# The first two value tiles opened together, and six accumulator banks with semaphores of their own for the tiles of own rows

## The chip, the cores and the metric

One Trainium2 chip; the program runs on all 8 cores, each of which computes one block of 128 prompt rows and one sample of 4 rows. The metric is the device time of the slowest core in microseconds. There is no exchange between the cores: each computes what it needs of the earlier rows by itself.

## The reference, cut to what matters

Two layers, then a last norm. Layer 0 is a pooling mixer, layer 1 forgetting attention; both start with an RMSNorm, and both add their result to `x`.

```
for i in (0, 1):
    h = rms_norm(x, norm_g[i])                 # x * rsqrt(mean(x*x) + eps) * g
    x = x + (pool_mixer(h) if i == 0 else fox(h))
y = rms_norm(x, final_norm)

# fox: q, k, v, z, f = split(h @ w_in);  logf = log_sigmoid(f + b_f)
# p = softmax(q.k / sqrt(d) + c[t] - c[s]), c = cumsum(logf);  o = p @ v
# result = (o * silu(z)) @ w_out
```

K, V and f are needed for all 1024 prompt rows and the 4 sample rows; q, z and the last product only for a core's own 132 rows. The sample also attends to 32 pages of cached K and V.

## The kernel before, in words

**Numbers.** Every product is made of float32r operands cut in a high and a low part: high x high, high x low and low x high. For an activation, ScalarE writes `h_hi` (line 645) and VectorE writes `h_lo` = x*g - h_hi (`norm_low`, line 1190). For a weight chunk of 128x1024, SyncE loads it (line 490), ScalarE casts the high part (`high`, line 638), and GpSimd (line 547) or, for each third chunk of the stage in question, VectorE (`low`, line 1318) subtracts for the low part. GpSimd also sums the squares of `x` over the eight channel tiles (line 554).

**Accumulators.** PSUM has eight banks. Banks 0 to 2 are half 0, banks 3 to 5 half 1; `aux` (6) and `b7` (7) serve small products. `product_tiles` gives every tile of a product one half in turn. `tile_start` on TensorE waits until the half's last tile has been read (`tile_free`), the last matmul of a tile raises `tile_done`, and VectorE raises `tile_free` after reading it (`freed`).

**From layer 0 to layer 1.** The last products of layer 0 are eight tiles (o,3,2,0..3) and (o,3,3,0..3), 18 matmuls each; VectorE adds each to one channel tile of `x` (`add_out`, line 1298), which lets ScalarE write `h_hi` and the square of that channel tile. In the last four of them VectorE does one `norm_low` after each `add_out`, and four more afterwards.

**Value tiles.** Then come three value tiles of quarter 0 (`value_tile`, lines 870 to 872): tile j holds rows 384j to 384j+383 in three banks, 272 columns wide (256 of V and 16 of f). For each channel tile k there are nine matmuls: for three row blocks h_hi x w_hi, h_hi x w_lo, h_lo x w_hi. The first tile waits for `h_lo` of channel tile k before those of k (line 1000). After the first tile, `norm_sum` (line 842) sums the squares over the channels, VectorE and ScalarE turn them into the factor `r`, and `norm_spread` (line 850), after k = 1 of the second tile, spreads `r` over the partitions. VectorE reads r in `norm_row`, then the tiles in `value_out`.

**Own tiles.** 16 tiles of own rows follow, q0 to q7 and g0 to g7 (g is the gate z): 16 matmuls of 264 columns each (line 823), one bank each, but each takes a whole half by turns. VectorE reads each tile (lines 1468 to 1470; 1483 to 1485), and in between does: `low` of the chunk three tiles on after q2, q5, g0 and g3; `forget_ratio` after q3; the scaling of q after q7; `forget_rows` after g0; `sample_queries` (18 small copies, lines 1444 and 1446) after g4. The weight chunks go through six slots; a slot is loaded again when TensorE has done the tile that used it. The last product of the kernel, w0 to w7, has the same kind of tile.

**Afterwards.** The value tiles of quarters 1 to 3, with the products for the sample's cached keys between them, the K tiles, the attention, the w tiles, the last norm.

## Time and profile before

| | us |
|---|---|
| median of 3 runs (1080.92 to 1081.43) | 1081.39 |
| the profiled execution, its own time | 1083.24 |
| its span, slowest core (core 1) | 1081.4 |
| spans of the eight cores | 1071.8 to 1081.4 |
| PE busy | 1019.6 (94%) |
| VectorE busy | 566.2 (52%) |
| GpSimd busy | 331.6 (31%) |
| ScalarE busy | 204.4 (19%) |

The span runs from the first to the last instruction of a core; the execution's own time lies 1.8 us above it. A matmul's start is measured, its end is modelled, so consecutive matmuls overlap in the rows, and the pitch between starts is what counts. The granted clock of TensorE is 1.00 at 2.4 GHz and 0.50 at 1.2 GHz.

### The profile page before, as it was taken

What the parts mean: (1) busy time and instruction counts of PE and PEld (TensorE: products, weight loads), DVE (VectorE), ACT (ScalarE), POOL (GpSimd) and SP (SyncE); (2) the same over time, 40 slices, a digit from 0 to 9 for tenths busy, and PEclk for the clock granted to TensorE, in tenths of its full rate; (3) what the DMA queues carried; (4) which work ended last, traced back from release to release, by engine and by line L of the source; (5) the groups of instructions that cost most, each with busy time, mean ns of one, the idle gap of its engine ahead of it and who ended that gap; (6) DMA issues with size and microseconds to landing.
All of it is one profiled execution on the core that took longest, in us unless ns stands there. A gap on an engine that the chain in (4) does not pass through costs nothing.

```text
span 1081.4 us, 16222 instructions; the slowest of 8 cores (1071.8 to 1081.4 us)
## 1 busy us (share of the span) xinstructions
PE 1019.6 (94%) x7258; PEld 964.0 (89%) x7258; DVE 566.2 (52%) x794; ACT 204.4 (19%) x258; POOL 331.6 (31%) x185
## 2 busy tenths in 40 slices
PE   5989999999999999999999999987899999999987
PEld 4889999999999999999999999887799998885556
DVE  5896335482326583336693337456566530014675
ACT  5301101102110102111001117134100011003542
POOL 6611213212213213122113126345355514422221
PEclk9999999999999999999999999697999999999999
DMA  8002111112121012121011122064176633558210
GB/s 256 30 30 68 40 41 58 50 30 69 31 59 59 30 31 67 30 75 43 30 49 49 30 71 69 1 193 159 51 248 225 226 111 125 188 173 224 71 40 21
DMA packets 29023, 93.29 MB, mean 86 GB/s; under 512 B 3413, under 2 KB 5749, under 8 KB 28794
## 3 DMA queue, kind: packets, MB, share of 16 engines
q1 hardware_dynamic: 19194, 58.22, 17.4%
q0 software_dynamic: 9328, 33.84, 10.1%
q8 instruction: 57, 0.93, 0.4%
q10 hardware_dynamic: 432, 0.19, 0.1%
q14 instruction: 12, 0.10, 0.0%
HBM read 90.04 MB, written 2.20 MB: 85 GB/s over the span
## 4 chain that ended last, share of the span: by engine, by line
PE 81%; DVE 12%; issue 1%; DMA 1%; ACT 1%; DVEq 0%
PE ps L794 61%; PE ps L870 3%; PE ps L871 3%; PE ps L872 3%; PE ps L823 3%; PE ps L1023 2%; DVE hl L1190 2%; PE ps L929 2%; PE ps L906 2%; DVE pp_nm L1586 1%; PE ps L1066 1%; PE ps L1031 1%; DVE x L1298 1%; DMA w_raw<-in_weights 1%; DVE t L1260 1%
## 5 line engine op out<-in xcount | busy, mean ns | idle before, releaser
L547 POOL TENSOR_TENSOR w_lo<-w_raw,w_hi 128x1024 fp32r<-128x1024 f32 (+2 forms) x98 | 223.0, 2284 | 602.2 <-ACT w_hi L638 602.0
L794 PE MATMUL ps<-hl,w_hi 128*128 128x344 f32 (+1 forms) x1920 | 359.8, 323 | 18.9 <-DVE hl L1190 13.4
L794 PEld LDWEIGHTS ps<-hl,w_hi 128*128 128x128 f32 x1920 | 311.9, 189 | 31.1 <-issue 28.0
L794 PE MATMUL ps<-hl,w_lo 128*128 128x344 f32 (+1 forms) x960 | 204.0, 320 | 0.4 <-issue 0.4
L638 ACT CAST w_hi<-w_raw 128x1024 fp32r<-128x1024 f32 (+2 forms) x105 | 101.6, 974 | 467.4 <-DMA w_raw<-in_weights 467.3
L794 PEld LDWEIGHTS ps<-hl,w_lo 128*128 128x128 f32 x960 | 161.3, 188 | 0.8 <-issue 0.8
L1298 DVE TENSOR_TENSOR x<-x,ps 128x1032 f32<-128x1032 f32 x64 | 78.6, 1229 | 71.8 <-PE ps L794 71.4
L870 PE MATMUL ps<-w_hi,hl 128*128 128x256 f32 (+1 forms) x288 | 85.6, 297 | 5.0 <-DVE hl L1190 4.6
L871 PE MATMUL ps<-w_lo,hl 128*128 128x256 f32 (+1 forms) x288 | 84.1, 292 | 0.0
L872 PE MATMUL ps<-w_hi,hl 128*128 128x256 f32 (+1 forms) x288 | 83.9, 291 | 0.0
L794 PE MATMUL ps<-y_hi,w_hi 128*128 128x344 f32 (+1 forms) x384 | 81.2, 320 | 2.5 <-DVE t L1285 1.6
L794 PE MATMUL ps<-y_lo,w_hi 128*128 128x344 f32 (+1 forms) x384 | 81.1, 320 | 0.0
L794 PE MATMUL ps<-y_hi,w_lo 128*128 128x344 f32 (+1 forms) x384 | 81.0, 319 | 0.0
L1279 DVE TENSOR_TENSOR t<-ps,r_bc 128x1032 f32<-128x1032 f32 x16 | 19.7, 1232 | 93.7 <-PE ps L794 93.7
L794 PEld LDWEIGHTS ps<-y_hi,w_hi 128*128 128x128 f32 x384 | 63.7, 188 | 3.3 <-issue 1.8
L794 PEld LDWEIGHTS ps<-y_hi,w_lo 128*128 128x128 f32 x384 | 64.1, 188 | 0.0
L794 PEld LDWEIGHTS ps<-y_lo,w_hi 128*128 128x128 f32 x384 | 63.9, 188 | 0.0
L870 PEld LDWEIGHTS ps<-w_hi,hl 128*128 128x128 f32 x288 | 56.7, 197 | 7.6 <-issue 4.7
L679 ACT ACTIVATE t<-t 128x1032 f32<-128x1032 f32 x16 | 17.1, 1068 | 240.4 <-DVE t L1279 240.4
L872 PEld LDWEIGHTS ps<-w_hi,hl 128*128 128x128 f32 x288 | 56.9, 198 | 0.0
L871 PEld LDWEIGHTS ps<-w_lo,hl 128*128 128x128 f32 x288 | 56.8, 197 | 0.0
L1285 DVE SCALAR_TENSOR_TENSOR t<-ps,par,t 128x1032 f32<-128x1032 f32 x16 | 20.7, 1293 | 68.4 <-PE ps L794 68.4
(222 smaller groups left out, 1277.9 us busy)
## 6 DMA issues: line engine op xcount, KB each, us to landing
w_raw<-in_weights SPq DMA_DIRECT2D x86, 512.0 KB, 6.0
x<-in_x_t SPq DMA_DIRECT2D x8, 516.0 KB, 13.9
w_raw<-in_weights SPq DMA_DIRECT2D x16, 256.0 KB
s_sb<-decay SPq DMA_DIRECT2D x1, 1024.0 KB, 8.9
w_raw<-in_weights SPq DMA_DIRECT2D x2, 408.0 KB
out_k<-k_all SPq DMA_DIRECT2D x1, 528.0 KB, 20.6
out_y<-out_g SPq DMA_DIRECT2D x2, 264.0 KB, 2.2
k_raw<-in_cache_k,k_idx POOLq DMA_INDIRECT x32
```

Of the source, the lines that this page charges most:

```text
L547: nc.gpsimd.tensor_tensor(w_lo[s][:, 0:width], w_raw[s][:, 0:width], w_hi[s][:, 0:width].bitcast(F32), ALU.subtract).then_inc(pool_wl, 1)
L638: nc.scalar.copy(w_hi[s][:, 0:width], w_raw[s][:, 0:width]).then_inc(act_wh, 1)
L794: mm = nc.tensor.matmul(out, w, a[b], start=first and i == 0, stop=last and i == 2)
L823: mm = nc.tensor.matmul(ps[:, 3 * half, 0:2 * OWN].rearrange("p (h t) -> p h t", h=2), w[:, c], both(k), start=k == 0 and w is w_hi[s], st ...
L870: nc.tensor.matmul(out, high, w_hi[s][:, c], start=k == 0, stop=False)
L871: nc.tensor.matmul(out, high, w_lo[s][:, c], start=False, stop=False)
L872: mm = nc.tensor.matmul(out, low, w_hi[s][:, c], start=False, stop=k == KT - 1)
L906: mm = nc.tensor.matmul(b7[32 * cg:32 * cg + 32, PAGE * hh:PAGE * hh + PAGE], q_bd[:, i, :], kt[:, i, :], start=j == 0, stop=j == 3, tile_ ...
L929: mm = nc.tensor.matmul(b7[32 * j:32 * j + 16, 0:256], turned_rows(p // 8)[:, p % 4, c:c + 4, :].rearrange("p c q -> p (c q)"), v_pg[PAGE_ ...
L1023: nc.tensor.matmul(ps[:, score_bank(r) + b, :], q_t[rows, f, 0:P], k_all[rows, f, 512 * b:512 * b + 512], start=True, stop=False, tile_pos ...
L1190: V.scalar_tensor_tensor(h_lo[:, k, :], x[:, k, :], par[:, W_G + KT * n + k:W_G + KT * n + k + 1], h_hi[:, k, :].bitcast(F32), ALU.mult, A ...
L1298: freed(V.tensor_tensor(row, row, half_ps(TILE[key][0]), ALU.add), key)
```

## The change

- `first_values` takes the place of the first two value tiles. It opens both halves first, then does for tile 0 and tile 1 all products of `h_hi` (k = 0 to 7, with w_hi and w_lo), then `norm_sum`, then for tile 0 and tile 1 the products of `h_lo`. `norm_spread` follows the second tile, and its last 8 columns lie beside tile 1; VectorE does `norm_row` after `value_out` of tile 0.
- VectorE does the four early `norm_low` after `add_out` of (o,3,2,2), (o,3,2,3), (o,3,3,0) and (o,3,3,1): two tiles earlier than before.
- The cast and the low part of the third value chunk come one channel tile earlier on ScalarE and GpSimd.
- The q, g and w tiles leave the turns of the halves. They get one bank each of the six, in rotation, and the semaphores `own_done` and `own_free`: a tile waits for the one six before it. Tiles 0 and 3 of them wait for value tiles 1 and 2 of quarter 0, and the two tiles after the g tiles wait for the own tiles in their half.

```diff
--- before.py
+++ after.py
@@ -201,7 +201,9 @@
             if c[1:] == (1, 1):
                 keys.insert(1, ("ft",))
         else:
-            keys = [c]
+            keys = [c] if c[0] not in OWN_KINDS else []
+            if c[0] in OWN_KINDS:
+                last_of[c] = c
         last_of.setdefault(c, keys[-1] if keys else None)
         for key in keys:
             half = sum(count) % 2
@@ -210,7 +212,15 @@
     return where, last_of
 
 
+OWN_KINDS = "qgw"
 TILE, LAST_TILE = product_tiles()
+OWN_TILE = {c: n for n, c in enumerate(c for c in CH if c[0] in OWN_KINDS)}
+OWN_BANKS = 6
+
+
+def own_bank(key):
+
+    return (3 * TILE["v", 0, "t", 1][0] + OWN_TILE[key]) % OWN_BANKS
 
 
 def build(nc, x_t, state_t, weights, small_w, b_forget, consts, pad, cache_k, cache_v, cache_logf, pages, pages_gu,
@@ -398,6 +408,7 @@
         act_wh, dve_wl, pool_wl = sem("act_wh"), sem("dve_wl"), sem("pool_wl")
         tile_done = [sem("tile_done0"), sem("tile_done1")]
         tile_free = [sem("tile_free0"), sem("tile_free1")]
+        own_done, own_free = sem("own_done"), sem("own_free")
 
         act_h, act_sq, pool_sq, dve_h, dve_v, act_r, dve_r = (
             sem(n) for n in ("act_h", "act_sq", "pool_sq", "dve_h", "dve_v", "act_r", "dve_r"))
@@ -427,11 +438,17 @@
 
         def wait_done(eng, key):
 
-            eng.wait_ge(tile_done[TILE[key][0]], TILE[key][1] + 1)
+            if key in OWN_TILE:
+                eng.wait_ge(own_done, OWN_TILE[key] + 1)
+            else:
+                eng.wait_ge(tile_done[TILE[key][0]], TILE[key][1] + 1)
 
         def wait_out(eng, key):
 
-            eng.wait_ge(tile_free[TILE[key][0]], TILE[key][1] + 1)
+            if key in OWN_TILE:
+                eng.wait_ge(own_free, OWN_TILE[key] + 1)
+            else:
+                eng.wait_ge(tile_free[TILE[key][0]], TILE[key][1] + 1)
 
         def wait_low(eng, n):
 
@@ -566,10 +583,9 @@
             for k in range(1, 4):
                 square_sum(1, k)
             low(N_MIX + 1)
-            for k in range(4, 6):
-                square_sum(1, k)
+            square_sum(1, 4)
             low(N_MIX + 2)
-            for k in range(6, KT):
+            for k in range(5, KT):
                 square_sum(1, k)
 
             k_rows = cache_k[0].rearrange("n k h d -> (n k) (h d)")
@@ -681,7 +697,7 @@
                     for k in range(4):
                         norm_tile(1, k)
             for k in range(4, KT):
-                if k == 6:
+                if k == 5:
                     high(N_MIX + 2)
                 norm_tile(1, k)
             root(1)
@@ -785,7 +801,17 @@
                 if n:
 
                     pe.wait_ge(tile_free[half], n)
+                if key in (("v", 1, "t", 0), ("ft",)):
+                    own = [m for c, m in OWN_TILE.items() if c[0] != "w" and own_bank(c) // 3 == half]
+                    pe.wait_ge(own_free, max(own) + 1)
                 return half
+
+            def own_start(key):
+                n = OWN_TILE[key]
+                if n in (0, 3):
+                    wait_out(pe, ("v", 0, "t", 1 + n // 3))
+                if n >= OWN_BANKS:
+                    pe.wait_ge(own_free, n - OWN_BANKS + 1)
 
             def three(outs, w_high, w_low, high, low, first, last):
 
@@ -816,19 +842,19 @@
 
             def own_part(key, n, both, ks):
 
-                half, s = TILE[key][0], SLOT[n]
+                s = SLOT[n]
                 for k in ks:
                     c = slice(P * k, P * k + P)
                     for w in (w_hi[s], w_lo[s]):
-                        mm = nc.tensor.matmul(ps[:, 3 * half, 0:2 * OWN].rearrange("p (h t) -> p h t", h=2), w[:, c], both(k),
+                        mm = nc.tensor.matmul(ps[:, own_bank(key), 0:2 * OWN].rearrange("p (h t) -> p h t", h=2), w[:, c], both(k),
                                               start=k == 0 and w is w_hi[s], stop=k == KT - 1 and w is w_lo[s])
                     if k == KT - 1:
-                        mm.then_inc(tile_done[half], 1)
+                        mm.then_inc(own_done, 1)
 
             own_rows = hl[:, 0:HL].rearrange("p (h t) -> p h t", h=2)
 
             def own_tile(key, n, both):
-                tile_start(key)
+                own_start(key)
                 own_part(key, n, both, range(KT))
 
             def blocks():
@@ -851,7 +877,7 @@
                                           start=True, stop=True)
                 mm.then_inc(pe_rb, 1)
 
-            def value_tile(q, j, ready=None, then=None):
+            def value_tile(q, j):
 
                 half, width = tile_start(("v", q, "t", j)), VALUE_WIDTH[q]
                 for k in range(KT):
@@ -859,8 +885,6 @@
                     s = SLOT[CH_AT[c]]
                     if at == 0:
                         wait_low(pe, CH_AT[c])
-                    if ready:
-                        ready(k)
                     c = slice(width * at, width * at + width)
                     for i in range(3):
                         first = T * k + P * (3 * j + i)
@@ -870,11 +894,39 @@
                         nc.tensor.matmul(out, high, w_hi[s][:, c], start=k == 0, stop=False)
                         nc.tensor.matmul(out, high, w_lo[s][:, c], start=False, stop=False)
                         mm = nc.tensor.matmul(out, low, w_hi[s][:, c], start=False, stop=k == KT - 1)
-                    if then and k == 1:
-                        then()
                     if (q, j) == (0, 2) and k + 1 in (VALUE_ROWS[0][0], VALUE_ROWS[0][0] + VALUE_ROWS[0][1]):
                         mm.then_inc(pe_v, 1)
                 mm.then_inc(tile_done[half], 1)
+
+            def first_values():
+
+                halves = [tile_start(("v", 0, "t", j)) for j in range(2)]
+                width = VALUE_WIDTH[0]
+                for low in range(2):
+                    for j, half in enumerate(halves):
+                        for k in range(KT):
+                            c, at = value_chunk(0, k)
+                            s = SLOT[CH_AT[c]]
+                            if low:
+                                pe.wait_ge(dve_h, KT + k + 1)
+                            elif j == 0:
+                                if at == 0:
+                                    wait_low(pe, CH_AT[c])
+                                pe.wait_ge(act_h, KT + k + 1)
+                            c = slice(width * at, width * at + width)
+                            for i in range(3):
+                                first = T * k + P * (3 * j + i)
+                                out = ps[:, 3 * half + i, 0:width]
+                                if low:
+                                    mm = nc.tensor.matmul(out, hl[:, KT * T + first:KT * T + first + P], w_hi[s][:, c],
+                                                          start=False, stop=k == KT - 1)
+                                else:
+                                    nc.tensor.matmul(out, hl[:, first:first + P], w_hi[s][:, c], start=k == 0, stop=False)
+                                    nc.tensor.matmul(out, hl[:, first:first + P], w_lo[s][:, c], start=False, stop=False)
+                        if low:
+                            mm.then_inc(tile_done[half], 1)
+                    if not low:
+                        norm_sum(1)
 
             def sample_decay_rows():
                 pe.wait_ge(dve_cs, 1)
@@ -997,9 +1049,8 @@
                         row_tile(c + (j,), n, y_hi, y_lo, 2, lambda k: pe.wait_ge(dve_y, 4 * g + 2 * (i // 2) + k + 1),
                                  P * j, 512)
                 elif c == ("v", 0, 0):
-                    value_tile(g, 0, ready=lambda k: pe.wait_ge(dve_h, KT + k + 1))
-                    norm_sum(1)
-                    value_tile(g, 1, then=lambda: norm_spread(1, ("v", 0, "t", 0)))
+                    first_values()
+                    norm_spread(1, ("v", 0, "t", 1))
                     value_tile(g, 2)
                 elif kind == "v" and g and i == 0:
                     for j in range(3):
@@ -1149,7 +1200,7 @@
                 key, n = ("w", 0, j), CH_AT["w", 0, j]
                 if 0 in ks:
                     wait_low(pe, n)
-                    tile_start(key)
+                    own_start(key)
                 own_part(key, n, lambda k: y_own[:, k, :, :], ks)
 
 
@@ -1179,7 +1230,7 @@
                 dve.wait_ge(dve_c, chain[0])
 
             def freed(ins, key):
-                ins.then_inc(tile_free[TILE[key][0]], 1)
+                ins.then_inc(own_free if key in OWN_TILE else tile_free[TILE[key][0]], 1)
 
             def taken(key):
 
@@ -1357,8 +1408,10 @@
                 elif i < 2 or g == NG - 1:
                     for j in range(4):
                         add_out(c, j)
-                        if c == ("o", NG - 1, 3):
-                            norm_low(1, j)
+                        if c == ("o", NG - 1, 2) and j >= 2:
+                            norm_low(1, j - 2)
+                        if c == ("o", NG - 1, 3) and j < 2:
+                            norm_low(1, 2 + j)
             for k in range(4, KT):
                 norm_low(1, k)
 
@@ -1449,13 +1502,13 @@
 
             V.tensor_copy(own_x[:, :, :], x[:, :, SEQ - P:SEQ + NQ]).then_inc(dve_own, 1)
             norm_factor(1)
-            norm_row(1, ("v", 0, "t", 0))
             dve.wait_ge(ld_bf, 16)
             link(V.memset(lf[0][:, TT, :], 0.0))
             dve.wait_ge(dve_own, 1)
             r_own = r_bc[:, SEQ - P:SEQ + NQ]
 
             value_out(0, 0)
+            norm_row(1, ("v", 0, "t", 1))
             value_out(0, 1)
             low(CH_AT["q", 0, 2])
             value_out(0, 2)
@@ -1464,7 +1517,7 @@
             for f in range(KT):
                 key = ("q", 0, f)
                 wait_done(dve, key)
-                src = ps[:, 3 * TILE[key][0], 0:2 * OWN]
+                src = ps[:, own_bank(key), 0:2 * OWN]
                 V.tensor_copy(q_t[:, f, :], src[:, 0:OWN]).then_inc(dve_q, 1)
                 dve.wait_ge(dve_q, f + 1)
                 freed(V.tensor_tensor(q_t[:, f, :], q_t[:, f, :], src[:, OWN:2 * OWN], ALU.add), key)
@@ -1479,7 +1532,7 @@
             for f in range(KT):
                 key = ("g", 0, f)
                 wait_done(dve, key)
-                src = ps[:, 3 * TILE[key][0], 0:2 * OWN]
+                src = ps[:, own_bank(key), 0:2 * OWN]
                 link(V.tensor_copy(z_t[:, f, :], src[:, 0:OWN]))
                 link(V.tensor_tensor(z_t[:, f, :], z_t[:, f, :], src[:, OWN:2 * OWN], ALU.add))
                 freed(V.tensor_tensor(z_t[:, f, :], z_t[:, f, :], r_own, ALU.mult), key)
@@ -1676,7 +1729,7 @@
             for j in range(KT):
                 key = ("w", 0, j)
                 wait_done(dve, key)
-                src = ps[:, 3 * TILE[key][0], 0:2 * OWN]
+                src = ps[:, own_bank(key), 0:2 * OWN]
                 link(V.tensor_tensor(own_x[:, j, :], own_x[:, j, :], src[:, 0:OWN], ALU.add))
                 freed(V.tensor_tensor(own_x[:, j, :], own_x[:, j, :], src[:, OWN:2 * OWN], ALU.add), key)
                 if j:
```

## Rows read from the trace of the kernel before

**Rows 1.** Cores: span, mean granted clock.

```profile
core 1: 1081.4 us, clock 0.980
core 2: 1080.4 us, clock 0.979
```

**Rows 2.** Windows, core 1: stretch, busy us of each engine (instructions), granted clock, DMA share.

```profile
45.00:640.00 595.00, 587.04 (x3720) 585.79 (x3719) 310.86 (x394) 71.13 (x76) 129.12 (x59) 1.00 0.15 46
...
669.60:714.60 45.00, 40.38 (x255) 39.06 (x254) 22.14 (x27) 9.70 (x11) 17.89 (x7) 0.77 0.12 35
714.60:769.00 54.40, 39.05 (x261) 38.05 (x260) 39.47 (x79) 22.18 (x28) 27.38 (x11) 0.84 0.52 166
769.00:860.00 91.00, 89.98 (x1034) 86.86 (x1034) 57.55 (x91) 5.47 (x6) 46.83 (x40) 1.00 0.62 201
```

**Rows 3.** Waits of PE, core 1: total us, times, longest.

```profile
PE ps L823 <- DVE z_t L1485: 10.1, 3, 5.3
PE ps L823 <- DVE q_t L1470: 5.2, 2, 4.4
```

**Rows 4.** Timeline of PE, value tiles: start, length, group, [idle before].

```profile
675.31 0.36 PE L870 MATMUL ps<-w_hi,hl 128*128 128x272 f32 x1 [2.05 <-DVE hl L1190]
...
688.49 3.53 PE L842 MATMUL ps<-ones,sq_sum 128*128 128x1 f32 x18
691.95 0.59 PE L870 MATMUL ps<-w_hi,hl 128*128 128x272 f32 x1
...
696.19 2.53 PE L850 MATMUL ps<-con,r_col 128*128 128x128 f32 x18
698.66 0.39 PE L870 MATMUL ps<-w_hi,hl 128*128 128x272 f32 x1
...
714.58 0.28 PE L823 MATMUL ps<-hl,w_hi 128*128 128x264 f32 x1
```

**Rows 5.** Timeline of PE, sums of squares of the first layer.

```profile
39.83 1.97 PE L842 MATMUL ps<-ones,sq_sum 128*128 128x1 f32 x18
```

**Rows 6.** Timelines of VectorE and GpSimd before the value tiles; line 1190.

```profile
661.32 1.23 DVE L1298 TENSOR_TENSOR x<-x,ps 128x1032 f32<-128x1032 f32 x1 [1.59 <-PE ps L794]
662.47 3.04 DVE L1190 SCALAR_TENSOR_TENSOR hl<-x,par,hl 128x1032 fp32r<-128x1032 f32 x1
...
661.96 2.45 POOL L554 TENSOR_TENSOR sq_sum<-sq_sum,sq 128x1032 f32<-128x1032 f32 x1 [0.22 <-ACT sq L649]
...
L1190 DVE SCALAR_TENSOR_TENSOR hl<-x,par,hl x16: 1281/3218/3464, 11.0 to 684.0; 128x1032 fp32r<-128x1032 f32 x16
```

**Rows 7.** Timeline of PE, own tiles.

```profile
732.10 0.56 PE L823 MATMUL ps<-hl,w_hi 128*128 128x264 f32 x1 [4.39 <-DVE q_t L1470]
...
737.74 0.29 PE L823 MATMUL ps<-hl,w_lo 128*128 128x264 f32 x1
...
768.72 0.28 PE L870 MATMUL ps<-w_hi,hl 128*128 128x256 f32 x1
```

**Rows 8.** Timeline of VectorE, own tiles.

```profile
722.65 1.90 DVE L1318 TENSOR_TENSOR w_lo<-w_raw,w_hi 128x1024 fp32r<-128x1024 f32 x1 [0.19 <-ACT w_hi L638]
...
741.73 3.43 DVE L1318 TENSOR_TENSOR w_lo<-w_raw,w_hi 128x1024 fp32r<-128x1024 f32 x1
...
758.60 5.14 DVE L1444 COPY q_bd<-q_t 32x32 f32<-32x32 f32 x16
...
765.67 0.30 DVE L1485 TENSOR_TENSOR z_t<-z_t,r_bc 128x132 f32<-128x132 f32 x1
```

**Rows 9.** Waits of VectorE, 714.6 to 766 us.

```profile
DVE q_t L1468 <- PE ps L823: 6.4, 3, 2.4
...
DVE z_t L1483 <- PE ps L823: 3.5, 2, 3.2
```

**Rows 10.** Core 2: line 870 (durations, first and last start), and its timeline of PE.

```profile
L870 PE MATMUL ps<-w_hi,hl x288: 276/282/597, 671.7 to 860.1; 128*128 128x256 f32 x108, 128*128 128x272 f32 x36
...
766.53 0.42 PE L870 MATMUL ps<-w_hi,hl 128*128 128x256 f32 x1
```

## The prediction

> **What bounds the kernel now.** I read the cores first: core 1 ends last, core 2 is 1.0 us behind it, so both have to be forecast [rows 1]. Then the windows of core 1: from 45 to 640 us PE is busy 587 of 595 us at a granted clock of 1.00, and from 769 to 860 us 90 of 91 [rows 2]. TensorE is the bound there, and the change takes no matmul away. Two stretches are different. The value tiles (669.6 to 714.6, 45.0 us) and the own tiles (714.6 to 768.7, 54.1 us) run with PE idle for 4.6 and some 15 us, at clocks of 0.77 and 0.84 [rows 2]. Both edits lie there. The waits name the cause in the own tiles: 15.3 us on VectorE's reading of the tile two before [rows 3]. In the value tiles the timeline shows a wait of 2.05 us for `h_lo`, and the matmuls up to 696 us then run at the low level, 1.2 GHz: 18 of them take 4.24 us (691.95 to 696.19), 0.236 each, where after 698.66 the remaining 126 take 15.92 us, 0.126 each, at 2.4 GHz [rows 4].
>
> **First part: value tiles.** Nothing is removed but waiting. The three tiles stay 216 matmuls, 216 x 0.126 = 27.3 us at the full clock. `norm_sum` took 3.53 us at 1.2 GHz [rows 4] and 1.97 in the first layer at 2.4 GHz [rows 5]; `norm_spread` 2.53 at 0.89 [rows 4], I take 2.2. That is 31.5 us.
>
> The order change has a price in front of it. `first_values` opens both halves, so it waits for the last `add_out` (x tile 7), and four `norm_low` now stand before that. VectorE's period in this phase is 1.23 us of `add_out` and 1.59 of waiting, 2.82 per tile, TensorE's pace [rows 6]. `norm_low` takes 1.28 us at best and 3.22 in the median: it ran 3.04 us from 662.47, ending 1.1 us after the GpSimd sum that ended at 664.41, so it waits for the GpSimd operation in progress [rows 6]. With the add of (o,3,2,2) at 661.32 - 2 x 2.82 = 655.7, four pairs of add and low and two adds end at 655.7 + 4 x (1.23 + L) + 2.46. With L = 1.28 VectorE is not late and TensorE's pace decides: last add at about 671.1. With L = 3.22 the last one is at 676.0. The low starts after an add that reads only one operand in SBUF, so 1.2 of GpSimd's 2.45 us are over by then: L = 1.2 + 1.1 = 2.3, which gives 672.3. I take 672.6, 3.0 us later than the 669.6 of before, in several TensorE waits of 0.3 to 1.3 us. The high products of both tiles (96) then last until 684.7. GpSimd has a low and three sums left at 672.5, each 2.45 at most and behind a `norm_low` of 1.1: done at 685.2, so `norm_sum` waits 0.5 us. The casts and low parts of the value chunks come one tile earlier and are ready at about 675, where they are used at 677: nothing. By 685 all `h_lo` are there, and the six microseconds of low products hide the way to `r`. Own tiles begin at 672.6 + 31.5 + 0.5 = 704.6 instead of 714.6: **10.0 us** on core 1. On core 2 the same 35.0 us stand after its 671.7 [rows 10]: 706.7.
>
> **Second part: own tiles.** At full clock 16 x 16 matmuls at 0.122 (0.126 x 264/272) are 31.3 us. Six banks don't give that, as they don't take away the other tie: the low parts for q5, g0, g3 and g6 are VectorE's, each behind the reading of the tile three before. So TensorE gets ahead of VectorE by two tiles more at most, and VectorE's own queue becomes the bound. Its length: from 714.6 until g6 is read at 765.97 [rows 8] are 51.4 us, of which it waited for TensorE 6.4 + 3.5 us [rows 9]. The first of the three q waits, 1.9 us, stays, as the low of q5 behind it waited for ScalarE, which casts as soon as the chunk has landed [rows 8]. That leaves 51.4 - 9.9 + 1.9 = 43.4. Some of the rest is blocking by GpSimd, which falls by chance: a low took 1.90 and another 3.43 us, where it has nothing to do for more than 1.2 [rows 8]. If half of some 8 us of that goes it is 39.5; I take 42. Value tile (1,0) needs g6 read (half 1). TensorE is through with g7 by about 36, for g6 can't start before g3 is read and its low made, at some 32. So a new wait of 5 to 6 us stands before (1,0), behind `sample_queries` (5.14 us for 16 copies [rows 8]). A wait of 4.39 us was followed by 5.64 us at the low level (732.10 to 737.74), where 25 matmuls at 0.122 take 3.1 [rows 7]: 2.5 us to pay. Own stage with it: 44.5 instead of 54.1 us, **9.6 us** on core 1 [rows 7].
>
> The semaphores and the extra waits add only sequencer work: nothing, as each replaces one. Uncovered, a wait for another engine costs about 0.2 us (0.22 and 0.19 us between ScalarE's end and the waiting operation [rows 6, 8]), 16 of them 3.2 us at most. Weight loads hang on TensorE's done, not on the reading, so they come earlier with it. The w tiles at the end had no wait on a bank: nothing.
>
> **Sum.** Core 1: 1081.4 - 19.6 = 1061.8. Core 2: its (1,0) starts at 706.7 + 44.5 = 751.2 instead of 766.5 [rows 10]: 1080.4 - 15.3 = 1065.1, now the slowest. The profiled execution (1083.24) would go to 1083.2 - 16.3 = 1066.9, the median, 1.85 us below it, to 1065.1.
>
> **A rule against it.** From 45 to 640 us the tiles alternate between two sets of three banks, and the clock stays 1.00 [rows 2]. The Trainium skill, TensorE: Matmul & The Clock Gate, section A second HAM failure mode: psum-queue depth-cycling, says that a kernel which cycled through PSUM banks each iteration made TensorE micro-idle between groups, so often that its clock swung between the two levels. By it the own tiles, now on six banks, might run at 1.2 GHz.
>
> **Rivals.**
> (a) *The low clock comes back in the value tiles.* The small waits before 672.6 add up to 3 us, and before, 2.05 us [rows 4] began a spell that lasted until 697. For it: more idle time in front. Against: each wait is shorter, and no `h_lo` wait follows. Before, the last low began at 684.0 [rows 6], TensorE didn't wait from then on, and 12 us later, at 696, the clock was still low [rows 4]; so some 52 matmuls at 0.11 us more, 5.7 us: 1071.
> (b) *Own tiles at 1.2 GHz throughout,* the rule above. 16 tiles x 3.6 us = 58 instead of 44.5, as VectorE then waits again: 13 us less gained, 1078. The trace speaks against it.
> (c) *VectorE's queue is shorter* (39.5) and no low clock follows: 5 us more, 1060.
> (d) *Given back later.* The value tiles that follow run with VectorE and GpSimd half busy and the cached keys fetched beside them [rows 2]; if these can't start earlier, or the own tiles' weights come late, half of the second part is lost: 1070.
> (e) *Slower.* The clock is low from the waits for the last adds to the end of value tile 2: 216 x 0.10 + 1.6 + 1 = 24 us against 16.3 gained: 1089. It decides from about 160 low-level matmuls on; before there were some 55.
> (f) *The edit doesn't loosen anything,* since the low parts tie TensorE to VectorE as before: only the first part, 1073.
>
> **How the numbers follow.** Forecast 0.61; (a) 0.14, (b) 0.03, (c) 0.07, (d) 0.07, (e) 0.03, (f) 0.04. All but (e) are faster; 0.01 is left for an even result. A measurement of this kernel can tell about 0.2% (2 us) from no change. Bounds of the forecast: VectorE's queue 39.5 to 43.4, last add 671.1 to 676.0, hence 1061 to 1070; with (a), (c) and (d) 1059 to 1073.5.
>
> **What would show it.** In the profile after: high products of both tiles from about 672.6 without a gap, `norm_sum` near 2.0 us, no `h_lo` wait, own tiles from 704 to 707; in them waits of 1 to 2 us on VectorE's low parts (line 1318), not on a bank; one wait of 5 us before value tile (1,0), on line 1485, with some 25 matmuls at 1.2 GHz behind it; (1,0) at 749 to 751 on cores 1 and 2. It is wrong if the first value matmul comes after 676, if the clock in the value tiles is under 0.9, or if the distance from (1,0) to the end is longer than before (312.7 us on core 1).

## The result, and the profile after

The median fell from 1081.41 us (1080.92 to 1083.18) to **1072.26 us** (1069.16 to 1072.47), four runs each: a ratio of 0.9888, 95% interval 0.9867 to 0.991. That is 9.2 us less, where the forecast had 16.3 less. In some executions of the kernels of this document the cores of one die or of both run at a lower granted clock and take longer; ratios here are of the others alone, medians and ranges in us of all. The profiled execution of after took 1069.16 us; its span is 1067.3, against 1081.4 [rows 1], 14.1 us less.

First the cores of after: span and mean granted clock. The order has turned. Core 1, the last before, is now the first to end, and the four cores of one die are the last four.

```profile
core 1: 1058.1 us, clock 0.994
core 2: 1058.8 us, clock 0.992
...
core 4: 1067.3 us, clock 0.989
...
die 0 (median of its cores): 1060.5 us, clock 0.991
die 1 (median of its cores): 1066.2 us, clock 0.989
```

Next the windows of core 1 in after, with the columns of [rows 2].

```profile
672.60:704.00 31.40, 31.40 (x252) 31.21 (x253) 18.90 (x24) 8.67 (x10) 16.88 (x7) 1.00 0.18 66
704.00:748.00 44.00, 32.82 (x258) 31.61 (x257) 40.27 (x79) 20.80 (x26) 27.62 (x11) 0.97 0.67 203
748.00:860.00 112.00, 111.59 (x1266) 108.28 (x1267) 67.20 (x111) 7.35 (x10) 51.86 (x46) 0.98 0.61 196
```

The value tiles last 31.4 us instead of 45.0, TensorE is busy in all of them, and the clock is 1.00 instead of 0.77. The own tiles last 44.0 instead of 54.4 at 0.97 instead of 0.84 (0.90 to 0.97 over the eight cores), and VectorE is busy 40.3 of those 44: that is the bound there now. Last, TensorE's timeline of core 1 where the stages meet, as in [rows 4, 7].

```profile
672.57 0.36 PE L924 MATMUL ps<-w_hi,hl 128*128 128x272 f32 x1 [1.37 <-issue]
...
684.70 1.96 PE L868 MATMUL ps<-ones,sq_sum 128*128 128x1 f32 x18
686.60 6.27 PE L921 MATMUL ps<-w_hi,hl 128*128 128x272 f32 x48
692.70 2.26 PE L876 MATMUL ps<-con,r_col 128*128 128x128 f32 x18
...
704.04 0.28 PE L849 MATMUL ps<-hl,w_hi 128*128 128x264 f32 x1
...
748.02 0.55 PE L894 MATMUL ps<-w_hi,hl 128*128 128x256 f32 x1 [7.39 <-DVE z_t L1538]
...
752.00 0.28 PE L894 MATMUL ps<-w_hi,hl 128*128 128x256 f32 x1
```

`norm_sum` takes 1.96 us (3.53 before), `norm_spread` 2.26 (2.53), and no wait for `h_lo` is left. A wait of 7.39 us stands before value tile (1,0), and 18 matmuls behind it run at the low level, 1.2 GHz: 3.98 us, where at the pitch after 752.00 they would take 2.1.

The stages of all eight cores, read from the start of their first matmul, as means in us over one profiled execution of each kernel (the experiments follow below). The last column is the slowest core's span.

| kernel | first value matmul | value tiles | own tiles | (1,0) to first w matmul | rest | mean end | last end |
|---|---|---|---|---|---|---|---|
| before | 671.2 | 42.5 | 51.7 | 288.1 | 23.3 | 1076.8 | 1081.4 |
| after | 674.7 | 31.5 | 44.3 | 289.7 | 23.2 | 1063.3 | 1067.3 |
| values only | 674.9 | 31.5 | 50.4 | 288.2 | 23.3 | 1068.4 | 1072.3 |
| own only | 671.5 | 42.3 | 45.3 | 289.9 | 23.2 | 1072.2 | 1079.1 |
| queries late | 674.3 | 31.5 | 40.5 | 289.3 | 23.3 | 1058.9 | 1061.8 |
| lows late | 674.7 | 33.0 | 45.7 | 290.0 | 23.2 | 1066.6 | 1071.7 |
| open each | 672.8 | 33.1 | 46.0 | 289.6 | 23.2 | 1064.7 | 1071.1 |
| lead of two | 674.8 | 31.5 | 51.2 | 288.1 | 23.3 | 1068.8 | 1075.5 |
| GpSimd lows | 674.7 | 31.5 | 47.6 | 290.3 | 23.2 | 1067.2 | 1072.8 |
| pages late | 674.8 | 31.5 | 46.5 | 289.4 | 23.2 | 1065.3 | 1070.2 |
| forget late | 674.3 | 31.5 | 37.5 | 289.6 | 23.2 | 1056.1 | 1062.2 |
| all | 673.1 | 32.7 | 37.1 | 289.5 | 23.3 | 1055.7 | 1058.2 |

So in these two executions the mean core gained 13.5 us: +3.5 at the start of the value tiles, -11.0 in them, -7.4 in the own tiles, +1.6 behind them.

### The profile page after: what moved, and what is told of

It reads as the page before. It is cut to its first block, busy times and chain, and to the rows that moved or that the text cites. A ratio compares the mean times of both kernels' runs of the same rounds, so it can differ in the third digit from the quotient of the medians.

```text
span 1067.3 us, 16218 instructions; the slowest of 8 cores (1058.1 to 1067.3 us)
## 1 busy us (share of the span) xinstructions
PE 1011.0 (95%) x7258; PEld 955.1 (89%) x7258; DVE 571.4 (54%) x794; ACT 204.1 (19%) x258; POOL 334.9 (31%) x185
## 3 DMA queue, kind: packets, MB, share of 16 engines
q0 software_dynamic: 9328, 33.84, 10.5%
## 4 chain that ended last, share of the span: by engine, by line
PE 79%; DVE 12%; DMA 1%; issue 1%; ACT 1%; POOL 1%; DVEq 0%
PE ps L820 61%; PE ps L894 2%; PE ps L895 2%; PE ps L896 2%; PE ps L1074 2%; PE ps L849 2%; PE ps L981 2%; PE ps L958 1%; DVE pp_nm L1639 1%; DMA k_raw<-in_cache_k,k_idx 1%; DVE x L1349 1%; PE ps L1117 1%; PE ps L1082 1%; DVE hl L1241 1%; DVE po_lo L1323 1%
## 5 line engine op out<-in xcount | busy, mean ns | idle before, releaser
L564 POOL TENSOR_TENSOR w_lo<-w_raw,w_hi 128x1024 fp32r<-128x1024 f32 (+2 forms) x98 | 225.8, 2314 | 584.5 <-ACT w_hi L654 584.5
L894 PE MATMUL ps<-w_hi,hl 128*128 128x256 f32 (+1 forms) x240 | 69.6, 290 | 7.8 <-DVE z_t L1538 7.4
L895 PE MATMUL ps<-w_lo,hl 128*128 128x256 f32 (+1 forms) x240 | 68.7, 286 | 0.0
L896 PE MATMUL ps<-w_hi,hl 128*128 128x256 f32 (+1 forms) x240 | 68.4, 285 | 0.0
L1604 DVE TENSOR_TENSOR k_all<-ps,r_bc 128x1032 f32<-128x1032 f32 x8 | 9.8, 1228 | 85.4 <-PE ps L820 85.4
L894 PEld LDWEIGHTS ps<-w_hi,hl 128*128 128x128 f32 x240 | 46.4, 193 | 9.3 <-issue 8.8
L1241 DVE SCALAR_TENSOR_TENSOR hl<-x,par,hl 128x1032 fp32r<-128x1032 f32 x16 | 46.0, 2918 | 5.7 <-ACT hl L661 5.7
```

The costliest lines, as they stand in the source:

```text
L564: nc.gpsimd.tensor_tensor(w_lo[s][:, 0:width], w_raw[s][:, 0:width], w_hi[s][:, 0:width].bitcast(F32), ALU.subtract).then_inc(pool_wl, 1)
L894: nc.tensor.matmul(out, high, w_hi[s][:, c], start=k == 0, stop=False)
L895: nc.tensor.matmul(out, high, w_lo[s][:, c], start=False, stop=False)
L896: mm = nc.tensor.matmul(out, low, w_hi[s][:, c], start=False, stop=k == KT - 1)
L1241: V.scalar_tensor_tensor(h_lo[:, k, :], x[:, k, :], par[:, W_G + KT * n + k:W_G + KT * n + k + 1], h_hi[:, k, :].bitcast(F32), ALU.mult, A ...
```

## The experiments

The theory tested is the prediction's: two separate stages, the first bound by the order of the operands, the second by VectorE's queue once the banks are loose. Each expectation names its rival. The first four ran together, with the kernel before at 1082.48 us; the next four with it at 1084.33; the last two with it at 1087.83.

**1. Values only.** The kernel before, with the first part of the change alone (the diff cut to its main lines, here and in 2).

```diff
-                    value_tile(g, 0, ready=lambda k: pe.wait_ge(dve_h, KT + k + 1))
-                    norm_sum(1)
-                    value_tile(g, 1, then=lambda: norm_spread(1, ("v", 0, "t", 0)))
+                    first_values()
+                    norm_spread(1, ("v", 0, "t", 1))
```

> The kernel before with the value tiles of the change alone; own tiles take turns on the two halves as before. Theory 1 (the two parts gain by themselves and add up; what the slowest core lost of it came later): value tiles start some 3.5 us later on each core and last 31.5 us instead of 39 to 45, own tiles last 50 to 54 us as before; the end of a core comes 7 to 8 us earlier in the mean, the ratio is 0.993 to 0.995. Theory 2 (the late opening of both halves eats the first part): ratio 0.997 or above.

**2. Own only.** The second part alone.

```diff
-                half, s = TILE[key][0], SLOT[n]
+                s = SLOT[n]
...
-                tile_start(key)
+                own_start(key)
```

> The change without its first part: value tiles and the early low parts as before, own tiles on six banks. Theory 1: value tiles 39 to 45 us as before, own tiles 44 to 45 us instead of 48 to 54, so 7 us earlier in the mean; the stretch from value tile (1,0) on 1.5 us longer, as it starts at the low clock; ratio 0.994 to 0.996. Theory 2 (own tiles carry the gain alone): ratio 0.990 or below. Theory 3 (the six banks lengthen the stretch that follows by 3 to 5 us, by when the gathers of keys start): that stretch is 292 us on the die that ends last and above its length in the first kernel of this call.

Measured: values only 1075.34 us, ratio 0.9938 (0.9921 to 0.9955); own only 1078.46, ratio 0.9951 (0.9933 to 0.9969). The shortfalls from 1 are 0.0062 and 0.0049, 0.0111 together, and the whole change has 0.0112. **The parts add up**, and neither pays the other. In the table each part moves its own stage alone: value tiles 31.5 with the first and 42.3 without, own tiles 45.3 with the second and 50.4 without. The rival that the rotation loosens nothing falls. The third theory of the second expectation is borne out in part: on the die that ends last the stretch behind (1,0) is 292.3 us in the mean, against 289.9 in experiment 1. Up to the first product of the sample's keys it is 1.6 us longer, which is the low clock; the other 0.8 stays open.

**3. Queries late.** `sample_queries` goes behind the last own tile on VectorE.

```diff
                 if f == 0:
                     forget_rows()
-                if f == 4:
-                    sample_queries()
+            sample_queries()
             mask_rows()
```

> The change, with the 18 copies of sample_queries after g7 has been read instead of after g4. Theory A (the 7.7 us wait before value tile (1,0) is VectorE's queue, of which these copies are 5.5 us, and a spell at 1.2 GHz follows from it): the wait falls to 2 us or less, the spell goes, own tiles last 38.5 us, and the stretch after them gets 1.5 us shorter; 7 us earlier than the change, ratio to before 0.982 to 0.985. Theory B (GpSimd's low parts or the weights end next): own tiles last 41 us or more, ratio 0.986 or above.

Measured: 1063.66 us, ratio 0.9839 (0.9815 to 0.9863), the change having 0.9888. Against after that is 8.6 us by the medians, and 5.5 by the mean core over all runs (1064.2 to 1058.7). The own tiles take 40.5 us, 2 us above what the first theory had and just short of the second's bound. TensorE's waits on core 1 of after, in 704 to 752 us (in total, times, longest):

```profile
PE ps L894 <- DVE z_t L1538: 7.4, 1, 7.4
PE ps L849 <- DVE w_lo L1369: 3.8, 3, 1.6
```

The same of this kernel, in 700 to 750:

```profile
PE ps L894 <- DVE z_t L1538: 2.7, 1, 2.7
...
```

The wait before (1,0) falls from 7.4 to 2.7 us (the theory had 2 or less): it was VectorE's queue, with `sample_queries` in it, that kept it from reading tile g6 and freeing the bank. How long that step takes in after is in VectorE's timeline and, last row, GpSimd's, both of core 1:

```profile
738.43 7.27 DVE L1497 COPY q_bd<-q_t 32x32 f32<-32x32 f32 x16
...
735.75 7.30 POOL L564 TENSOR_TENSOR w_lo<-w_raw,w_hi 128x1024 fp32r<-128x1024 f32 x3 [4.57 <-ACT w_hi L654]
```

The 16 copies take 7.27 us, 5.14 before [rows 8]; three low parts of GpSimd in a row lie beside them. One by one, not all are slow. The first copy, and one from behind the second:

```profile
738.43 2.36 DVE L1497 COPY q_bd<-q_t 32x32 f32<-32x32 f32 x1
...
743.11 0.17 DVE L1497 COPY q_bd<-q_t 32x32 f32<-32x32 f32 x1
```

Two of the 16 are caught beside a low part (2.36 and 2.28 us) and the others take 0.17 each; before, one was caught (2.36). In this experiment, with no low part beside them, all 16 take 2.96 us. On every core it is the same, 5.14 before, 7.27 in after.

**4. Lows late.** The four early `norm_low` back where they were before the change.

```diff
-                        if c == ("o", NG - 1, 2) and j >= 2:
-                            norm_low(1, j - 2)
-                        if c == ("o", NG - 1, 3) and j < 2:
-                            norm_low(1, 2 + j)
+                        if c == ("o", NG - 1, 3):
+                            norm_low(1, j)
```

> The change, with the four early norm_low back behind the adds of the last four tiles. Theory A (putting them two tiles earlier costs nothing before the value tiles, since VectorE would be as late either way): the first value matmul comes at the same 672 to 677 us and the time is within 1 us of the change. Theory B (VectorE is late by them wherever they stand, but further on there are fewer behind the last add): the first value matmul comes 1 us later, by the low that stands between the last two adds. Theory C (GpSimd blocks them less there): 1 to 2 us earlier.

Measured: 1073.32 us, ratio 0.9911 (0.989 to 0.9933). The first value matmul starts at 674.7, as with the early ones: putting them two tiles earlier costs nothing in front of the value tiles. (Three `norm_low` still stand before the last add here, four in after.) But the idle time has another shape, by TensorE's timeline of core 1:

```profile
674.17 0.37 PE L924 MATMUL ps<-w_hi,hl 128*128 128x272 f32 x1 [3.23 <-issue]
...
674.50 0.42 PE L924 MATMUL ps<-w_hi,hl 128*128 128x272 f32 x1
```

One wait of 3.23 us, where after has four small ones (0.15, 0.28, 0.43, 1.37), and a low clock behind it, with matmuls of 0.42 us instead of 0.29: the value tiles take 33.0 us instead of 31.5 (32.8 to 33.0 on every core). There the early ones are worth 1.5 us. The mean core over all runs ends at 1066.5 us, in after at 1064.2; by the ratios the two kernels can't be told apart.

**5. Open each.** `first_values` opens the second half only before that half's own high products.

```diff
-                halves = [tile_start(("v", 0, "t", j)) for j in range(2)]
+                halves = [TILE["v", 0, "t", j][0] for j in range(2)]
...
+                        if not low:
+                            tile_start(("v", 0, "t", j))
```

> The change, with half 1 opened only before the high products of the second value tile, so that the first one needs half 0 alone. Theory A (the 1.69 us before the second value matmul and the late opening are the wait for the last add alone): value tiles begin about 1.3 us earlier, TensorE is then ahead of the high part of channel tile 7 by less than a tile, and all of 1.3 us arrives at the own tiles, unless the sums of squares (ready at 685) end next; ratio to the change 0.9985 to 0.9995. Theory B (the sum of squares decides when norm_sum can start): own tiles begin when they did, time unchanged.

Measured: 1071.41 us, ratio 0.9873 (0.9845 to 0.9901). The first matmul comes 1.9 us earlier, and 1.6 of it is lost again in the value tiles (33.1 instead of 31.5). TensorE's timeline of core 2:

```profile
684.67 2.07 PE L868 MATMUL ps<-ones,sq_sum 128*128 128x1 f32 x18 [0.24 <-POOL sq_sum L571]
686.67 7.79 PE L923 MATMUL ps<-w_hi,hl 128*128 128x272 f32 x48
```

The sums of squares are not there yet, which costs some 0.5 us, and on six of the eight cores the clock is low for 18 matmuls behind `norm_sum`: the 48 low products take 7.79 us, 6.27 in after. Those six need 33.5 us for the value tiles, the other two 32.0. The own tiles start 0.3 us earlier than in after: nothing that a run can tell. So opening both at once costs nothing in the end, but not for the sums alone.

**6. Lead of two.** Six banks and their semaphores stay, but a tile waits for the one two before it.

```diff
-                if n >= OWN_BANKS:
-                    pe.wait_ge(own_free, n - OWN_BANKS + 1)
+                if n >= 2:
+                    pe.wait_ge(own_free, n - 2 + 1)
```

> The change, with the six banks kept but each own tile waiting for the one two before it, as in the kernel before. Theory A (the depth of the rotation is what shortened the own tiles): they last 49 to 52 us and the wait before value tile (1,0) falls to about 1 us or goes; ratio to before 0.993 to 0.995, that of the value tiles alone. Theory B (separate semaphores or banks, not the depth): 44 us, time as the change.

Measured: 1077.3 us, ratio 0.992 (0.9888 to 0.9953). TensorE's waits on core 1:

```profile
PE ps L849 <- DVE z_t L1538: 8.8, 4, 4.2
PE ps L849 <- DVE q_t L1523: 2.2, 1, 2.2
```

The own tiles are at 51.2 us, and the waits are again on the reading of a tile, as in [rows 3]; the wait before (1,0) is gone, as expected, and the ratio lies just outside the first theory's 0.993 to 0.995. The distance is what shortened them, not the banks' order nor the new semaphores. In return no low clock follows at (1,0): 288.1 us behind it, as before.

**7. GpSimd lows.** GpSimd makes the low parts for q5, g0, g3 and g6 as well.

```diff
-VECTOR_LOWS = [0, 2] + [CH_AT["qg"[j // KT], 0, j % KT] for j in range(2, 2 * KT, 3)]
+VECTOR_LOWS = [0, 2, CH_AT["q", 0, 2]]
```

> The change, with the low parts of q5, g0, g3 and g6 on GpSimd instead of VectorE. Theory A (VectorE's own queue is the bound and these four parts are some 6 to 8 us of it): the waits of 1 to 2 us between own tiles change their releaser to GpSimd, the 7.7 us wait shrinks by some 5 us, own tiles last 39 to 41 us; ratio to before 0.984 to 0.986. Theory B (GpSimd becomes the bound: 15 lows of 2.4 us are 36 us, and weights land late for some): own tiles last 42 us or more.

Measured: 1074.74 us, ratio 0.9908 (0.9883 to 0.9932). GpSimd's groups of core 1 in 704 to 752 us, of after and then of this kernel (busy us, mean ns, idle before):

```profile
L564 POOL TENSOR_TENSOR w_lo<-w_raw,w_hi 128x1024 fp32r<-128x1024 f32 x11 | 28.1, 2572 | 12.6 <-ACT w_hi L654 12.6
```

```profile
L564 POOL TENSOR_TENSOR w_lo<-w_raw,w_hi 128x1024 fp32r<-128x1024 f32 x15 | 36.7, 2476 | 6.8 <-ACT w_hi L654 6.8
```

And its waits of TensorE:

```profile
PE ps L894 <- issue: 5.3, 1, 5.3
PE ps L849 <- POOL w_lo L564: 5.0, 6, 3.2
```

15 low parts of 2.5 us are 36.7 of the 48 us, and TensorE now waits for them: 47.6 us of own tiles instead of 44.3. The wait before (1,0) shrinks by 2 us on core 1 and not at all on two others. Nor is VectorE's queue shorter without its four low parts: until it has read g6 it is busy 42.5 us in the mean of the cores, 40.1 in after. Four to six of its passes over 144 elements (see experiment 9) now take over 2 us, where in after one to three do.

**8. Pages late.** The first four gathers of cached V wait for the first K tile, some 12 us later.

```diff
-                    wait_done(pool, ("v", 3, "t", 2))
+                    wait_done(pool, ("k", 0, 0))
```

> The change, with the first four gathers of value pages waiting for K tile 0 instead of value tile (3,2). Theory A (the pauses of 3 to 4.5 us on the cores of one die between the seventh group of sample products and the eighth come from TensorE's instructions arriving late behind two sets of gathers at once): these pauses go or fall under 1.5 us, the die that ended last ends 3 us earlier, ratio to before 0.985 to 0.987. Theory B (one set of gathers is enough, or another cause): the pauses stay at 3 us or more, time as the change or, if pages come late for the K tiles, longer.

The question came from the stretch behind (1,0). On the four cores of one die it is some 5 us longer in after, and there TensorE pauses four times. TensorE on core 4 of after, and the first of GpSimd's four gathers on it:

```profile
849.80 0.44 PE L958 MATMUL ps<-kt,q_bd 128*32 128x128 f32 x5 [0.29 <-issue]
850.53 0.45 PE L958 MATMUL ps<-kt,q_bd 128*32 128x128 f32 x6 [0.29 <-issue]
851.98 1.10 PE L820 MATMUL ps<-hl,w_hi 128*128 128x344 f32 x6 [1.00 <-issue]
853.42 0.72 PE L820 MATMUL ps<-hl,w_lo 128*128 128x344 f32 x3 [0.34 <-issue]
```

```profile
847.78 0.94 POOL L634 DMA_INDIRECT v_pg<-in_cache_v,v_idx  x1 [1.73 <-PE ps L896]
```

The same core in this experiment:

```profile
862.39 0.44 PE L958 MATMUL ps<-kt,q_bd 128*32 128x128 f32 x6 [0.29 <-issue]
863.12 1.04 PE L820 MATMUL ps<-hl,w_hi 128*128 128x344 f32 x5 [0.30 <-issue]
...
865.96 0.94 PE L820 MATMUL ps<-hl,w_hi 128*128 128x344 f32 x5 [0.38 <-issue]
```

```profile
860.36 0.94 POOL L634 DMA_INDIRECT v_pg<-in_cache_v,v_idx  x1 [15.15 <-PE ps L820]
```

**The pauses move with the first gather**: the first one ends 2.0 us after its start in both, and 2.0 to 2.2 on every core that has them, in all profiles. From (1,0) to the w tiles the die with the pauses is 3.2 us longer than the other here, 4.9 in after, and 3.3 to 5.2 in the kernel before and in experiments 1 to 7. So the pauses stay, as the second theory had it, and that they got cheaper is not shown; the idle time in the rows of core 4 of after is 1.9 us, so they alone are not the whole difference. The time, 1070.35 us, ratio 0.9872 (0.9847 to 0.9896), can't be told from that of the change. What makes TensorE pause stays open. That its instructions come late is not supported: the packet of the instruction queue starts 1.9 to 3.4 us after the first gather on the cores of after, with a pause or without, and within 0.7 us of it in this experiment, where the pauses keep their distance to the gather.

**9. Forget late.** Experiment 3, and `forget_ratio` and `forget_rows` moved behind the own tiles too (the Ln of ScalarE and the store of logf with them).

```diff
-                if f == 3:
-                    forget_ratio()
...
-                if f == 0:
-                    forget_rows()
-                if f == 4:
-                    sample_queries()
+            forget_ratio()
+            forget_rows()
+            sample_queries()
             mask_rows()
```

> As the run with the copies late, and forget_ratio and forget_rows also after g7 has been read (ScalarE's logarithm with them, the store of log f two loads later). Theory A (VectorE's queue, and in it small operations of 0.23 us that GpSimd's low parts hold up for 2.3 us each, sets the own tiles' length and its scatter): own tiles last 34 to 37 us on all cores with a scatter of 1 us, against 39 to 43; no wait over 2 us before (1,0); the tile of forget rows then waits some 2 us; ratio to before 0.979 to 0.981. Theory B (the loads or GpSimd's low parts are nearly as long): own tiles 38 us or more, ratio 0.983 or above.

It goes back to one sight in the traces: some of the same small operations take ten times as long where GpSimd works beside them. Such an operation is called caught here. VectorE on core 1 of after, and GpSimd:

```profile
712.88 0.23 DVE L1447 TENSOR_SCALAR lf<-lf 128x144 f32<-128x144 f32 x1
713.15 2.39 DVE L1448 TENSOR_SCALAR lf<-lf 128x144 f32<-128x144 f32 x1
715.58 2.40 DVE L1449 TENSOR_TENSOR lf<-lf,lf 128x144 f32<-128x144 f32 x1
...
713.06 4.74 POOL L564 TENSOR_TENSOR w_lo<-w_raw,w_hi 128x1024 fp32r<-128x1024 f32 x2 [2.16 <-ACT w_hi L654]
```

And in experiment 5, rows of VectorE, GpSimd and TensorE on core 1:

```profile
715.28 2.46 DVE L1448 TENSOR_SCALAR lf<-lf 128x144 f32<-128x144 f32 x1
717.77 2.32 DVE L1449 TENSOR_SCALAR lf<-lf 128x144 f32<-128x144 f32 x1
720.13 2.31 DVE L1450 TENSOR_SCALAR lf<-lf 128x144 f32<-128x144 f32 x1
...
715.25 7.10 POOL L564 TENSOR_TENSOR w_lo<-w_raw,w_hi 128x1024 fp32r<-128x1024 f32 x3 [1.50 <-ACT w_hi L654]
...
727.63 0.59 PE L849 MATMUL ps<-hl,w_hi 128*128 128x264 f32 x1 [5.35 <-DVE w_lo L1371]
```

A pass over 144 elements takes 0.23 us alone and 2.39 where it is caught. In `forget_ratio` two were caught on core 1 of after, in experiment 5 three, and there TensorE waited 5.35 us at g0 and the own tiles took 49 us. How often a core is caught changes from one to the next, and the kernel ends with the slowest. With the passes of `forget_rows`, four were caught on one core of experiment 4 and on two of experiment 5, and their own tiles took 49.2, 49.0 and 47.9 us; on all other cores of these two it was one to three, and 43.7 to 47.2 us.

Measured: 1062.65 us (1059.83 to 1064.04), ratio 0.9774 (0.9725 to 0.9823; the kernel before scattered more beside it, so the interval is wide). The own tiles take 37.5 us, 36.4 to 38.7 over the cores: shorter by 3.0 than in experiment 3 (39.1 to 42.8), and more even. The first theory had 34 to 37 and a scatter of 1 us, and no wait over 2 us before (1,0), which was 2.4: a little short of it, with the ratio a little better than forecast. The passes themselves no longer stand before g6, so how much of the 3.0 us is catches, and how much the passes' own length, this run doesn't tell. It is the fastest version: 9.6 us under after by the medians and 8.7 by the mean core over all runs (1064.2 to 1055.5); experiment 3 lies 1.0 and 3.2 us above it.

**10. All.** Experiments 9, 5 and 8 in one kernel, with their diffs as above.

> As the one before, with half 1 opened for the second tile alone and the first page gathers after K tile 0. Theory A (both are worth what they were alone): value tiles begin 1.9 us earlier and last 33 us instead of 31.5, so 0.3 us gained; the pauses on one die move by 14 us and shrink by 1 us; 1 us together, ratio 0.001 below the one before. Theory B: no difference that can be measured.

Measured: 1072.59 us (1060.03 to 1106.61), ratio 0.9796 (0.9712 to 0.988), which rests on three executions of 1060.03, 1062.44 and 1066.12 us; the first of them is the profiled one, own tiles 37.1 us. Its interval holds that of 9: no difference can be claimed.

## Why the prediction was right, and where it was wrong

**Value tiles: right, but for what the early low parts cost.** On core 1 the first matmul was forecast for 672.6 and came at 672.57; the stretch for 31.5 + 0.5 and was 31.47, as `norm_sum` did not wait; the own tiles for 704.6, and began at 704.04. `norm_sum` and `norm_spread` had their times at the full clock. The early `norm_low` took 3.43, 2.30, 2.46 and 1.82 us, 2.5 in the mean, where L was 2.3. What failed is the share of the early `norm_low` in the 3 us ahead. The last `add_out` on core 1, before and after:

```profile
671.71 1.22 DVE L1298 TENSOR_TENSOR x<-x,ps 128x1032 f32<-128x1032 f32 x1
...
671.24 1.23 DVE L1349 TENSOR_TENSOR x<-x,ps 128x1032 f32<-128x1032 f32 x1 [0.29 <-PE ps L820]
```

Counted from the start of the add for (o,3,2,2), the last add ends after 17.2 us in the kernel before and in experiment 4, and after 17.0 in after and in experiment 5, on all cores. The low parts don't make it later. Before, the first value matmul stood 0.1 us behind the add before the last, at 13.9 us; now it stands 0.1 us behind the last one. That is the common opening, 3.2 us. In experiment 5 it stands again behind the add before the last, which the early low parts have put off to 15.5 us. And core 1's hit is partly luck: core 2 was forecast for 674.7 and came at 672.22, cores 3 and 4 came after 676 (676.81 and 677.14), one of the prediction's own signs of being wrong. These differences come from ahead of this stage: the add for (o,3,2,2) starts between 655.1 and 660.0 us.

**Own tiles: the mechanism right, a term too small.** Waits of 1.6 us at most on low parts, none on a bank (the three of experiment 3's first view), VectorE as the bound, one wait before (1,0). The term "I take 42" for VectorE's queue is the one that was mis-sized: 44.0 on core 1 and 44.3 in the mean, above the 39.5 to 43.4 of its own bounds, and up to 49 on single cores in experiments with the same own tiles. Those bounds let the blocking by GpSimd only stay or shrink. The windows of core 1 until g6 is read, before and after, VectorE being the third engine:

```profile
714.58:765.97 51.39, 36.04 (x245) 35.04 (x244) 39.38 (x78) 21.57 (x27) 27.38 (x11) 0.86 0.55 175
...
704.04:747.92 43.88, 32.78 (x258) 31.56 (x256) 40.19 (x79) 20.72 (x26) 27.58 (x11) 0.97 0.67 204
```

VectorE is busy 0.8 us longer (38.9 and 40.1 us in the mean of the cores), and its waits for own tiles fall from 9.9 us [rows 9] to 1.7. The blocking moved to other operations and did not shrink. The copies grew from 5.14 to 7.27 us and the scaling of q from 1.26 to 2.28, while the four low parts fell from 7.8 to 5.2. In `forget_ratio` two passes were caught in after, and two before as well:

```profile
725.53 2.31 DVE L1395 TENSOR_SCALAR lf<-lf 128x144 f32<-128x144 f32 x1
727.87 2.34 DVE L1396 TENSOR_TENSOR lf<-lf,lf 128x144 f32<-128x144 f32 x1
```

The wait was 7.4 us instead of 5 to 6. The low clock behind it cost 1.9 us instead of 2.5 (18 matmuls, not 25). With own tiles and clock together the mean core gained 5.8 us, where the same working gives 7.2. The distance from (1,0) to the end, which was to show an error if it grew, fell on core 1 (312.7 to 310.1 us) but grew from 311.4 to 312.9 in the mean of the cores; the low clock that the prediction itself had charged there is about that much.

This blocking is what the Trainium skill, SBUF — State Buffer, section Who interferes with whom, describes: VectorE shares a pair of ports with GpSimd as an exclusive lock, and an operation that needs it while the other has it is blocked altogether. The trace agrees: 2.39 us beside a low part, 0.23 without, and 2.36 against 0.17 for a copy.

**The rotation's clock: the rival did not come out.** The granted clock in the own tiles, on six banks in rotation, is 0.97 on core 1 and 0.90 at least on the others, and tiles at 1.2 GHz throughout would show 0.50 there. In experiment 9, with the same rotation and shorter waits, it is 1.00 on every core. The rule weighed ahead of it (the Trainium skill, TensorE: Matmul & The Clock Gate, section A second HAM failure mode: psum-queue depth-cycling) has no sign here: experiment 6 rotates through the same six banks with a lead of two, and loses its time in waits for VectorE.

**The slowest core: wrong.** The step "core 2: 1080.4 - 15.3 = 1065.1, now the slowest" took each core's time behind (1,0) as before. Core 2 ended at 1058.8 and core 4 last, at 1067.3. The four pauses hit the cores of one die, and in the profiled execution of before that was the die of cores 1 and 2. Core 1 there, TensorE's timeline (two of its four pauses):

```profile
863.82 0.44 PE L906 MATMUL ps<-kt,q_bd 128*32 128x128 f32 x6 [0.34 <-issue]
...
866.09 0.79 PE L794 MATMUL ps<-hl,w_hi 128*128 128x340 f32 x4 [0.57 <-issue]
```

In every later profile, of after and of the ten experiments, it was the other die. From (1,0) to the w tiles the cores of die 0 took 289.7 us before and 287.2 after, those of die 1 286.4 and 292.1: the die with the pauses 3.3 us more than the other before, 4.9 more after. That they belong to the execution rather than to the kernel is suggested by the spans: in 28 of the 29 further executions of the kernel before that the ratios count, the second die ended later than the first by the mean of its cores, by up to 9.8 us. So the profiled execution, from which each core was continued, was not the usual one. Core 4 had also come late to the value tiles, 2.5 us behind the mean core.

**The sum.** Forecast -16.3, in the profiled executions -14.1, by the medians -9.2. By the mean over cores the forecast's own steps give +3.0 - 10.5 - 7.2 = -14.7, and -13.5 was measured; the missing 1.2 is the own stage. Between -14.1 and -9.2 stand the executions that happened to be profiled: before it took 1.8 us more than the median, which the forecast allowed for, and after it was the fastest of four, 3.1 us under the median, which it could not know. In the four runs of after the mean core ended at 1063.3, 1064.1, 1064.7 and 1064.6 us, and the last core 4.0, 6.3, 5.8 and 6.1 later, the profiled one being the first of each. In the 29 executions of before just named the last core stood 2.6 to 12.9 us behind the mean, 5.2 in the median. That after scatters more is therefore not shown. The catches in the own tiles (experiments 5 and 9) and the pauses on one die (experiment 8) feed the scatter of every version; how it divides between them was not measured. The profile of before shows one execution, and a forecast of two cores of it had no term for that.

So 1072.26 us lies above the 1061 to 1070 that the forecast worked out for itself. It lies inside the 1059 to 1073.5 that makes room for rivals (a), (c) and (d), but none of these came about: no low clock in the value tiles, a longer queue and not a shorter one, and behind (1,0) only the low clock that was forecast and the pauses. The number is even nearest to rival (f), 1073, which experiments 1 and 2 rule out. The direction and both mechanisms were forecast; that the time falls within the wide range is luck.

## What to carry to other kernels

When a wait on a buffer goes, sum up the queue of the engine that frees it: here six banks gave only what VectorE's own list allowed, and another 9 us (experiment 9) came from moving small work that nobody waits for, out of that list. Where a small VectorE operation is caught beside a busy GpSimd, price it by the length of GpSimd's operation, not by its own, and expect the catches to differ from core to core. Blocking that was there before should be expected to stay unless a reason says which operation gets free of it. Where the metric is the slowest of eight cores, forecast the mean and the distance to the last one separately, from more than one execution, and don't continue the cores that happened to be last.

## What the runs showed of the hardware that was not expected

- Three to five pauses of TensorE of 0.2 to 1.1 us idle time, some 2 to 6 us after the first gather of cached V was issued, on all four cores of one die and on none of the other, in each of the twelve profiles. In after that die is 4.9 us longer from (1,0) to the w tiles. Moving the gathers moved them; their cause is open.
- A wait of about the same length is followed by a low clock on some cores and not on others. In experiment 3 core 1 waited 2.73 us before (1,0) and went on at the full pitch of 0.12 us:

```profile
746.50 0.36 PE L894 MATMUL ps<-w_hi,hl 128*128 128x256 f32 x1 [2.73 <-DVE z_t L1538]
746.69 0.28 PE L895 MATMUL ps<-w_lo,hl 128*128 128x256 f32 x1
```

  Four other cores of that kernel, with waits of 2.74 or 2.75 us, needed 29.6 us from there to the first product of the sample's keys instead of 28.0. In experiment 5 a wait of 0.2 to 0.3 us and the one-column matmuls of `norm_sum` were followed by a low clock on six cores and not on two.
- Three passes over 144 elements, 0.7 us of work, held VectorE for 7.1 us (experiment 5), and two of 16 small copies for 4.6 us (after), always beside a low part of GpSimd.
